# Two modulation pieces formed during the K and V projections, slots of the up weights swapped, and h split by turns, in a one-core transformer block

### What does this kernel compute?

```python
mod = (silu(c) @ w_ada + b_ada)
sh1, sc1, g1, sh2, sc2, g2 = split(mod, 6)          # 2048 columns each
h = rmsnorm(x, g_norm_mix) * (1 + sc1) + sh1
q, k, v, iq, ik, iw, bg, cg, xc, gate_a, gate_b = split(h @ w_in)
o_a = sparse_attention(q, k, v, iq, ik, iw)         # top 64 keys by an index score
y_a = o_a @ w_a_up
y_b = (bg * short_conv(cg * xc, conv_w)) @ w_b_out
merged = sigmoid(gate_a) * y_a + sigmoid(gate_b) * y_b
x = x + g1 * (merged @ w_o)
h = rmsnorm(x, g_norm_ffn) * (1 + sc2) + sh2
x = x + g2 * moe(h)                                 # 4 groups of 8 experts, 2 chosen in one group
out = rmsnorm(x, g_norm_final)
```

### What was edited?

1. The first two modulation pieces of the main loop (g1, columns 0 to 511) are formed by VectorE inside the kv phase, one ahead of the index weights `iw` and one behind them; their two loads go out right behind the first index loads. The first turn of the main loop is written out separately and no longer forms them.
2. Slots 2 and 3 swap roles in the gate and output phases: the up weights go to slot 3, which Q frees early in the last turn of the main loop, and the modulation piece to slot 2, which BG frees late.
3. ScalarE splits h in turns with the weights (weights 0, h 0, h 1, weights 1, h 2, h 3), and TensorE waits for two low parts of h ahead of the first half of a gate block and four ahead of the second, instead of for all four.

```diff
@@ -329,25 +331,36 @@
...
-            with sp.Fori(0, 2) as i:
+            def load_idx(i):
                 for b in range(2):
-                    at = sp.snap(i * 512 + COL_IQ + b * UNIT)
+                    at = i * 512 + COL_IQ + b * UNIT
                     claim(f"w{1 + b}", "idx", i)
-                    sp.dma_start(slot_view(1 + b, KC), in_v[:, :, bass.ds(at, UNIT)])\
-                        .then_inc(slot_in[f"w{1 + b}"], 16)
-            with sp.Fori(0, KV) as i:
+                    sp.dma_start(slot_view(1 + b, KC), in_v[:, :, at:at + UNIT]).then_inc(slot_in[f"w{1 + b}"], 16)
+
+            def load_main(i, n, at):
+                claim(f"w{n}", "main", i)
+                sp.dma_start(slot_view(n, KC), in_v[:, :, bass.ds(at, UNIT)]).then_inc(slot_in[f"w{n}"], 16)
+
+            def load_ada(i, pos, b, at):
+                claim(f"w{4 + b}", "main", i, pos)
+                sp.dma_start(slot_view(4 + b, KC), ada_v[:, :, bass.ds(at, UNIT)]).then_inc(slot_in[f"w{4 + b}"], 16)
+
+            load_idx(0)
+            load_ada(0, 0, 0, 2 * D)
+            load_ada(0, 0, 1, 2 * D + UNIT)
+            load_main(0, 3, COL_Q)
+            load_idx(1)
+            load_main(0, 0, COL_CG)
+            load_main(0, 1, COL_XC)
+            load_main(0, 2, COL_BG)
+            for b in range(2):
+                load_ada(0, 1, b, 3 * D + b * UNIT)
+            with sp.Fori(1, KV) as i:
...
+                        load_main(i, n, sp.snap(i * UNIT + col))
...
+                        load_ada(i, pos, b, sp.snap(i * 512 + (2 + pos) * D + b * UNIT))
...
@@ -357,17 +370,17 @@
 
                 gate_unit(0, COL_GA)
                 at = sp.snap(i * UNIT)
-                claim("w2", "gate", i)
+                claim("w3", "gate", i)
                 for q in (4, 0):
-                    sp.dma_start(slot_view(2, KC)[:, q:q + 4, :], a_up_v[:, q:q + 4, bass.ds(at, UNIT)])\
-                        .then_inc(slot_in["w2"], 16)
-                sp.dma_start(slot_view(2, KC)[:, 8:16, :], b_out_v[:, :, bass.ds(at, UNIT)])\
-                    .then_inc(slot_in["w2"], 16)
+                    sp.dma_start(slot_view(3, KC)[:, q:q + 4, :], a_up_v[:, q:q + 4, bass.ds(at, UNIT)])\
+                        .then_inc(slot_in["w3"], 16)
+                sp.dma_start(slot_view(3, KC)[:, 8:16, :], b_out_v[:, :, bass.ds(at, UNIT)])\
+                    .then_inc(slot_in["w3"], 16)
                 gate_unit(1, COL_GB)
                 at = sp.snap(i * UNIT + 4 * D)
-                claim("w3", "gate", i)
-                sp.dma_start(slot_view(3, KC), ada_v[:, :, bass.ds(at, UNIT)]).then_inc(slot_in["w3"], 16)
-            for n, src, col in ((0, o_v, 0), (2, ada_v, 5 * D), (1, o_v, UNIT)):
+                claim("w2", "gate", i)
+                sp.dma_start(slot_view(2, KC), ada_v[:, :, bass.ds(at, UNIT)]).then_inc(slot_in["w2"], 16)
+            for n, src, col in ((0, o_v, 0), (3, ada_v, 5 * D), (1, o_v, UNIT)):
...
                     .then_inc(b2_in, 16)
-            claim("w3", "out")
-            sp.dma_start(slot_view(3, KC), ada_v[:, :, 5 * D + UNIT:5 * D + 2 * UNIT]).then_inc(slot_in["w3"], 16)
+            claim("w2", "out")
+            sp.dma_start(slot_view(2, KC), ada_v[:, :, 5 * D + UNIT:5 * D + 2 * UNIT]).then_inc(slot_in["w2"], 16)
 
...
@@ -390,9 +403,9 @@
                     sp.dma_start(slot_view(b, KC), o_v[:, :, bass.ds(at, UNIT)])\
                         .then_inc(slot_in[f"w{b}"], 16)
                     at = sp.snap(i * 512 + 5 * D + b * UNIT)
-                    claim(f"w{2 + b}", "out", i)
-                    sp.dma_start(slot_view(2 + b, KC), ada_v[:, :, bass.ds(at, UNIT)])\
-                        .then_inc(slot_in[f"w{2 + b}"], 16)
+                    claim(f"w{3 - b}", "out", i)
+                    sp.dma_start(slot_view(3 - b, KC), ada_v[:, :, bass.ds(at, UNIT)])\
+                        .then_inc(slot_in[f"w{3 - b}"], 16)
 
...
 
             for n in (4, 5):
                 act.wait_ge(slot_free[f"w{n}"], before(f"w{n}", "gate") + 1)
+            def h_high(q):
+                if q == 2:
+                    for n in range(4):
+                        emptied(act, f"pb{n}", "gate")
+                a.activation(hH[:, 4 * q:4 * q + 4, :], hT[:, 4 * q:4 * q + 4, :], ACT.Copy).then_inc(hH_ready, 1)
+
             high(0, 0, False)
+            h_high(0)
+            h_high(1)
             high(0, 1, False)
-
-            for n in range(4):
-                emptied(act, f"pb{n}", "gate")
-            for q in range(4):
-                a.activation(hH[:, 4 * q:4 * q + 4, :], hT[:, 4 * q:4 * q + 4, :], ACT.Copy).then_inc(hH_ready, 1)
+            h_high(2)
+            h_high(3)
             high(0, 2, False)
             high(0, 3, False)
 
@@ -658,7 +676,7 @@
                     ahead = 2 * n + 4
                     if n == 2:
                         filled(act, "L1", "gate", i, 1)
-                        act.sem_inc(slot_free["w2"], 1)
+                        act.sem_inc(slot_free["w3"], 1)
 
                     if n < 2 or (n < 3 and more):
...
             with pe.Fori(0, 8) as i:
                 def branch(name, j, half, src):
                     emptied(pe, name, "gate", i, j)
-                    w = unit(2)
+                    w = unit(3)
                     for q in range(8):
                         last = mm(bank[name][:, 0:S], w[:, 8 * half + q, j * P:(j + 1) * P], src[:, q, :],
                                   start=(q == 0), stop=(q == 7))
@@ -994,6 +1012,7 @@
                     for x in range(2):
                         m = 2 * n + x
                         pe.wait_ge(wL_ready, i * 8 + m + 1)
+                        pe.wait_ge(hL_ready, 2 + 2 * x)
...
-                slot(2, "gate", i)
+                slot(3, "gate", i)
                 for j in range(2):
                     branch("L0", j, 0, oT).then_inc(full["L0"], 1)
                     branch("L1", j, 1, zT).then_inc(full["L1"], 1)
-                    pe.wait_ge(hL_ready, 4)
                     gate_block(2 * j)
                     gate_block(2 * j + 1)
                 pe.wait_ge(acc_ready, before("acc", "gate", i) + 1)
                 emptied(pe, "M", "gate", i)
                 mm(bank["M"][:, 0:P], ones[:, :], acc[:, 0, 0:P], start=True, stop=True)\
-                    .then_inc(slot_free["w3"], 1)
+                    .then_inc(slot_free["w2"], 1)
                 mm(bank["M"][:, P:UNIT], ones[:, :], acc[:, 0, P:UNIT], start=True, stop=True)\
...
-                    slot(2 + b, "out", i)
+                    slot(3 - b, "out", i)
...
                     emptied(pe, "M", "out", i, b)
                     mm(bank["M"][:, 0:P], ones[:, :], acc[:, b, 0:P], start=True, stop=True)\
-                        .then_inc(slot_free[f"w{2 + b}"], 1)
+                        .then_inc(slot_free[f"w{3 - b}"], 1)
...
 
+            def modulation(n, b, phase, i, pos=None):
+                dve.wait_ge(slot_in[f"w{n}"], landed(f"w{n}", phase, i, pos))
+                weigh(acc[:, b, :], W[:, n, :].rearrange("p (k n) -> p k n", k=KC), range(KC), 0)
+
...
                 dve.sem_inc(free[f"A{b}"], 1)
 
+            modulation(4, 0, "main", 0, 0)
             filled(dve, "A1", "kv", 0, 2)
             dve.sem_inc(slot_free["w0"], 1)
             v.tensor_scalar(iw[:, :, :], bank["A1"][:, 0:32].rearrange("p (h e) -> p h e", h=2),
                             HEAD ** -0.5 * IDX_HEADS ** -0.5, None, ALU.mult).then_inc(iw_ready, 1)
             dve.wait_ge(iw_ready, 1)
             dve.sem_inc(free["A1"], 1)
+            modulation(5, 1, "main", 0, 0)
             leave("kv")
...
-            with dve.Fori(0, KV) as i:
-                enter("main", i)
+            def main_run(i, first=False):
+                if first:
+                    enter("main0")
+                else:
+                    enter("mainv", i - 1)
...
-                modulation(4, 0, "main", i, 0)
-                modulation(5, 1, "main", i, 0)
+                if not first:
+                    modulation(4, 0, "main", i, 0)
+                    modulation(5, 1, "main", i, 0)
                 masked(0)
                 masked(1)
                 mod_row(0, "main", i, 0, i * 512)
...
-                leave("main")
-
+                leave("main0" if first else "mainv")
+
+            main_run(0, first=True)
+            with dve.Fori(1, KV) as i:
+                main_run(i)
...
 
                 merge(0)
-                modulation(3, 0, "gate", i)
+                modulation(2, 0, "gate", i)
                 merge(1)
```

More of the change, by code:

```diff
@@ L81 @@
     ("norm1", 1, dict(L0=2, L1=2, T0=2, T1=1, A0=1, A1=1, v=5)),
-    ("kv", 1, dict(w4=1, w5=1, w0=1, A0=3, A1=3, O=1, M=1, v=4)),
+    ("kv", 1, dict(w4=1, w5=1, w0=1, A0=3, A1=3, O=1, M=1, v=34)),
     ("idx", 2, dict(w1=1, w2=1, A0=2, A1=2, L0=4, L1=4, qs0=2, qs1=2, rel0=4, rel1=4, v=8)),
@@ L85 @@
     ("main", 4, dict(w3=1, w0=1, w1=1, w2=1, w4=2, w5=2, A0=4, A1=4, L0=2, L1=2, T0=2, T1=2, O=1, M=4,
```

(11 more changed lines are left out.)

### What does the profiler show before the change?

How to read it: one execution, slowest core, us unless ns; L and a number is a source line. 1 busy time by engine, 2 the same in 40 slices (tenths; PEclk the granted TensorE clock), 3 DMA queues, 4 the chain that set the end, 5 groups by cost and what they waited for, 6 DMA issues and landing times.

```text
span 1931.7 us, 26481 instructions
## 1 busy us (share of the span) xinstructions
PE 1815.8 (94%) x9929; PEld 1066.0 (55%) x9929; DVE 720.3 (37%) x1389; ACT 374.6 (19%) x548; POOL 250.7 (13%) x127
## 2 busy tenths in 40 slices
PE   4599899998999999898899999999999999999994
PEld 0178788886999999798333333333333333333331
DVE  0021776666344335444442232322323223222233
ACT  1001111112333331343111112111121111211111
POOL 1000000001555554664000000000000000000000
PEclk8689999999999999899899999999999999999997
DMA  9945778875667757998699999999999999999981
GB/s 399 409 144 173 224 255 266 263 242 194 214 207 243 245 175 244 304 306 310 275 401 425 421 418 419 413 416 421 416 422 414 419 418 417 416 415 418 418 360 44
DMA packets 231537, 627.95 MB, mean 325 GB/s; under 512 B 10684, under 2 KB 186836, under 8 KB 187604
## 3 DMA queue, kind: packets, MB, share of 16 engines
q1 hardware_dynamic: 229552, 621.97, 84.5%
q10 hardware_dynamic: 1956, 5.60, 0.8%
HBM read 622.82 MB, written 2.10 MB: 324 GB/s over the span
## 4 chain that ended last, share of the span: by engine, by line
PE 87%; DMA 6%; DVE 5%; issue 1%; ACT 0%; DVEq 0%; SPq 0%; ACTq 0%
PE bank_A L1152 23%; PE bank_T L1138 12%; PE bank_A L799 11%; PE bank_L L1104 6%; PE bank_L L985 6%; DMA weight_slots<-in_w_ada 6%; PE bank_OM L1127 4%; PE bank_A L1001 3%; PE bank_A L1000 3%; PE bank_A L1002 3%; PE bank_T L1127 3%; DVE ada_acc L1254 2%; PE bank_L L1113 2%; PE bank_A L1166 1%; PE bank_OM L1031 1%
## 5 line engine op out<-in xcount | busy, mean ns | idle before, releaser
L1152 PE MATMUL bank_A<-weight_slots,region_m 128*64 128x512 f32 x2048 | 452.0, 594 | 1.5 <-DVE region_m L1676 1.5
L1152 PEld LDWEIGHTS bank_A<-weight_slots,region_m 128*64 128x64 f32 x2048 | 144.2, 137 | 299.4 <-issue 299.4
L799 PE MATMUL bank_A<-region_a,weight_slots 128*128 128x256 f32 (+1 forms) x1344 | 287.2, 375 | 2.3 <-DVE region_a L1282 2.2
L799 PEld LDWEIGHTS bank_A<-region_a,weight_slots 128*128 128x128 f32 x1344 | 252.0, 194 | 34.8 <-issue 6.5
L1138 PE MATMUL bank_T<-weight_slots,region_m 128*64 128x512 f32 x1024 | 232.3, 595 | 1.5 <-DVE region_m L1694 1.5
L1671 DVE TENSOR_TENSOR x_resid<-x_resid,bank_OM 128x512 f32<-128x512 f32 x130 | 83.5, 684 | 390.4 <-PE bank_OM L1127 390.4
L1254 DVE SCALAR_TENSOR_TENSOR ada_acc<-weight_slots,c_T,ada_acc 128x256 f32<-128x256 f32 x360 | 188.7, 524 | 12.9
L486 POOL TENSOR_TENSOR weights_low<-weight_slots,weights_high 128x1024 fp32r<-128x1024 f32 x64 | 157.7, 2475 | 198.8 <-ACT weights_high L640 197.1
L1000 PE MATMUL bank_A<-h_high,weights_high 128*128 128x256 f32 x512 | 147.8, 289 | 0.0
L1002 PE MATMUL bank_A<-h_high,weights_low 128*128 128x256 f32 x512 | 144.8, 283 | 0.0
L1001 PE MATMUL bank_A<-h_low,weights_high 128*128 128x256 f32 x512 | 144.8, 283 | 0.0
(11 more groups left out here) (298 smaller groups left out, 1821.1 us busy)
## 6 DMA issues: line engine op xcount, KB each, us to landing
weight_slots<-in_w_e_gate SPq DMA_DIRECT2D x128, 1024.0 KB, 9.3
weight_slots<-in_w_e_up SPq DMA_DIRECT2D x128, 1024.0 KB, 11.4
weight_slots<-in_w_e_down SPq DMA_DIRECT2D x64, 2048.0 KB, 9.0
weight_slots<-in_w_ada SPq DMA_DIRECT2D x48, 2048.0 KB, 9.5
weight_slots<-in_w_in SPq DMA_DIRECT2D x38, 2048.0 KB, 13.5
weight_slots<-in_w_o SPq DMA_DIRECT2D x8, 2048.0 KB, 10.6
weight_slots<-in_w_a_up SPq DMA_DIRECT2D x16, 512.0 KB, 3.9
weight_slots<-in_w_b_out SPq DMA_DIRECT2D x8, 1024.0 KB, 8.0
```

Source lines behind the costliest of these rows:

```text
L799: last = mm(bank[name][:, t0:S], w[:, k, j * P:(j + 1) * P], hT[:, k, t0:], start=(k == 0), stop=(k == KC - 1))
L1152: last = mm(A0[g * TILE:(g + 1) * TILE, :], hsel[:, ks % HC, ks // HC, :], w[:, g, k, :], start=(ks == 0), stop=(ks == KC - 1), skip_group ...
```

### How fast was the old version?

| | before |
|---|---|
| median of the timed runs | 1933.21 us |
| the profiled execution's own time | 1933.46 us |
| its span in the profile | 1931.7 us |
| TensorE matmul busy | 1815.8 us (94%) |
| VectorE busy | 720.3 us (37%) |
| ScalarE busy | 374.6 us (19%) |
| GpSimd busy | 250.7 us (13%) |
| mean granted TensorE clock | 0.969 |
| DMA | 627.95 MB, mean 325 GB/s |
| the chain that ended last, TensorE's share | 87% |

### Did it help?

Change in run time: -0.75%.

The kernel after takes 1918.0 us (median of 6 runs, 1917.17 to 1918.8) against 1932.64 us for the kernel before (6 runs). The ratio is 0.9925, with a 95% interval of 0.9912 to 0.9937: about 14.6 us less. The forecast was 1916.5 us, with a range of 1913.5 to 1921.

The account below looks back on a forecast made before the run. TensorE, busy 94% of the span, was taken to set the end, so the gain is what leaves its two stalls: 1933.2 - 8.5 - 8.3 = 1916.4 us. Predicted 1916.5 us, range 1913.5 to 1921.

Parts of the forecast that it names:

- two sums: Savings at TensorE's two stalls: 8.5 us in the main loop's first turn, 8.3 us at the head of the gate phase.
- main cause: Main loop's first turn: with both modulation pieces formed earlier, 17.49 us shrinks to 8.97 us, 8.5 us saved.
- second term: Head of the gate phase: the 7.39 us wait for up weights goes, branches end near 479.0 us, 8.3 us earlier.
- gate head: Head of the gate phase: up weights there early, only ScalarE's copy of the attention output remains; branches end 8.3 us earlier.
- the step that had the low parts of h ready in time: Gate phase: first half needs two pieces of h, ready near 477.5 us; second finds the rest near 481.5, as needed.
- The fear for the expert loads: Tile loop: late expert slots and reordered loads might starve the DMA engines by some 20 us, giving 1937 us.
- first stall: Main loop's first turn: TensorE waits 5.06 us for the first modulation piece, then runs a slow block; 8.5 us to save.

### Why was the prediction right in its time and wrong in one of its two sums?

The kernel before took 1932.64 us and the kernel after 1918.0; 1916.5 was forecast, inside 1913.5 to 1921. The main cause was named rightly and measured as foreseen; the second term was taken for more than three times what it was, and by luck a gain of 2.9 us that nobody forecast hid half of that. Without it the time would have been about 1920.9 us, at the very edge of the range.

- **Main cause, right: the first two modulation pieces formed while VectorE was idle.** This gave 8.8 us of the 14.7 by which the span shrank. The forecast said that TensorE's stretch from the first logits to the second partition sum would shrink from 17.49 to 8.97 us, 8.5 us saved, and that the two pieces are hidden in the kv phase. It measured 8.65 us, 8.8 saved. With these early pieces alone added to the kernel before, the same stretch took 8.64 us and the kernel 1923.43 us against 1933.96; with them alone left out of the kernel after it took 17.49 us again and the kernel 1928.45, also against 1933.96. Three things went together: a wait of 5.06 us for the first piece, the half clock behind it (granted 0.50 to 0.56 from 232 to 237 us, the 1.2 GHz level; a block of 8.72 us instead of 7.07), and a wait of 1.25 us for the row that VectorE had not yet added. With the wait gone the block runs in 7.07 us.

- **The gate head, wrong in size: 8.3 us forecast, 2.4 measured.** The gate head is TensorE's stretch from its last attention values to the second pair of branches (the matmuls over the up weights). The forecast had the wait for the up weights (7.39 us) vanish, and it did: TensorE's branches begin 1.13 us behind the attention values, held by ScalarE's copy alone, and take 7.17 us instead of 9.20. What failed is the step that had the low parts of h ready in time, two as the first half block needs them and four as the second does. The second half was forecast to find them 10.4 us behind the values, and began at 15.4 us. The forecast times are those of low parts as fast as in the kernel before, where the four took 7.15 us together: 1.59, 3.37, 1.21 and 1.21. The 3.37 was the warning: that piece ran beside a GpSimd subtraction nearly from its start, the first overlapped one less, the last two ran alone. In the kernel before GpSimd had only two weight pieces to work on, since the second gate weights are loaded behind the up weights and were late with them; with those weights there early, GpSimd works almost without a gap, and all four pieces of h took 12.49 us. TensorE waited 0.45 and 3.51 us, and the clock stood at 0.50 for some 3 us soon behind that. With GpSimd held back until the low parts of h were made, these took 5.97 us, the wait was gone, the first gate turn was 5.5 us shorter (18.90 against 24.43 us) and the kernel took 1912.77 us. That is most of the 5.9 us which the forecast had too many.

- **Why the two engines slow each other.** Each piece of h takes 1.21 us alone and each weight piece 2.37 us; side by side they take 3.4 and 3.3 us, a little under their sum of 3.58. So they take turns, and the trace of the kernel after shows it in the ends: GpSimd's pieces end at 469.30, 472.63 and 475.91 us, VectorE's at 470.38, 473.71 and 477.00, each 1.1 us behind GpSimd's, and each next one of GpSimd's 2.2 to 2.3 us behind that. The Trainium skill, page "SBUF — State Buffer", section "Who interferes with whom", says that a VectorE instruction with two SBUF inputs contends with a GpSimd instruction that reads SBUF, through an exclusive lock. The trace agrees: both subtractions have two SBUF inputs, and the piece that ran while TensorE and the DMA engines were idle, and ScalarE for two thirds of the time, was as slow as the others.

- **The split of h by turns, right in kind.** It lets TensorE do the first half block ahead of the stall. With the split undone in the kernel after, TensorE waited 7.10 us for the low parts, the gate head was 3.5 us longer and the kernel took 1927.54 us; counted from the attention values, its gate head was 1.1 us longer even than that of the kernel before. So without the split the slot swap turns a wait of 7.39 us for a load into one of 7.10 us for VectorE.

- **Not forecast: 2.9 us at the very end.** TensorE's gap between the last tile's transposes and the closing matmuls went from 8.5 to 5.6 us. It has nothing to do with the pieces, the slots or h: eight waits already met, put once into TensorE's program in the kernel before, gave a gap of 5.5 us and 1929.97 us, a ratio of 0.9983 (0.9973 to 0.9993). The five kernels whose TensorE program has 4450 to 4454 instructions show 5.5 to 5.6 us, the three with 4442 to 4446 show 8.1 to 8.6. The difference lies in one instruction, the first branch of a loop of overflow tiles that are all skipped: 3.38 us in the kernel before, 0.47 in the kernel after, and in the eight kernels 2.93 to 3.50 us in the long gaps and 0.36 to 0.47 in the short. The Trainium skill, page "Runtime: NRT & Kernel Launch", section "Instruction fetch mechanics", says that a taken branch whose target is not among the instructions already fetched stalls until they are. The traces fit it: in the long gaps a 16 KB packet of the instruction queue starts 0.6 to 1.0 us behind the start of that branch, and in the short ones that packet came before the gap. The profile names no engine for the packet, and no run shows why these program lengths move the fetch.

- **The fear for the expert loads did not come true.** The forecast had the first expert's third slot load some 9 us later at no cost. Counted from the load of the first slot it went out 9.3 us later (24.2 against 14.9 us). In the kernel after, TensorE's waits between the gate loop and the tile loop are those of before (9.1 us for the low parts of the merged value, 7.9 us in the routing), and none is for a DMA. The tile loop was not starved: from the second pair of branches to the last tile's transposes it is 1402.42 us against 1402.25.

- **Two errors that met, by luck.** Forecast 8.5 + 8.3 = 16.8 us. Measured in the trace: 8.8 - 0.3 at the first stall and behind it, 2.4 at the gate head, 2.9 in the tail, and 0.8 ahead of the first logits, less 0.2 between: 14.4 us up to the closing matmuls, of a span 14.7 us shorter. The 0.8 is no more than scatter: in the kernel before and the two kernels that only add met waits to it behind this stretch, the first logits start at 226.03, 224.04 and 225.67 us.

### What carries over to other kernels?

Before an engine's work is priced from a trace, look at what ran beside it: the spread of 1.2 to 3.4 us within four equal instructions came from a neighbour here, and the change that fed the neighbour earlier made all of them slow. When two engines take turns, let the one go first whose result is needed first; one wait on the other engine was worth 5.2 us here. And when a change of under 0.5% is judged, compare the gaps in parts that it does not touch: a few instructions more in a program can be worth 3 us.

### What did the runs show of the hardware that was not expected?

- A VectorE subtraction of 128x1024 elements takes 1.21 us alone and 3.37 to 3.41 us beside GpSimd subtractions of the same size, which themselves go from 2.37 to 3.3 us; the durations hold the time in which the other engine has its turn.
- Four instructions more in TensorE's program, all of them met waits far ahead of the place, shortened a gap at the end of the program from 8.5 to 5.5 us; each of the eight kernels profiled falls on one side or the other by its program's length. One skipped branch takes 2.93 to 3.50 us on one side and 0.36 to 0.47 on the other, with a 16 KB packet of the instruction queue inside it in the first case.
- The stretch from the K projection to the first logits took between 123.3 and 128.0 us in the profiles of these kernels (101.85 to 225.17 us with GpSimd held back, 101.31 to 229.30 with the early pieces alone); between after and the kernel with the split undone, whose TensorE programs are the same there, it was 123.35 and 126.63 us, with a granted clock from 150 to 160 us of 0.98 and 0.76. What sets this was not tried.
